# Two transformer blocks on one core: token moments of one layer norm, taken tile by tile

**Profiler page.** How to read it: one execution, slowest core, us unless ns; L and a number is a source line. 1 busy time by engine, 2 the same in 40 slices (tenths; PEclk the granted TensorE clock), 3 DMA queues, 4 the chain that set the end, 5 groups by cost and what they waited for, 6 DMA issues and landing times. The chain is left out here.

```text
span 3127.5 us, 36553 instructions
## 1 busy us (share of the span) xinstructions
PE 2972.3 (95%) x13772; PEld 2311.3 (74%) x13772; DVE 1756.9 (56%) x2902; ACT 1354.5 (43%) x2025; POOL 1090.7 (35%) x538
## 2 busy tenths in 40 slices
PE   6899999999989999999999999999999998999998
PEld 4676677888856667788887777878777886777775
DVE  5577673222246767432213654656677137898996
ACT  4365434223245553422324454323344234676774
POOL 1242344444423324354442654444444431000001
PEclk9999999999999999999998999999999999999999
DMA  6112563433321136384332333723442235899995
GB/s 231 54 61 75 175 203 115 141 132 100 113 91 55 54 108 232 121 319 141 102 114 73 130 125 111 232 84 110 125 121 64 94 108 229 337 392 376 380 392 191
DMA packets 188504, 501.22 MB, mean 160 GB/s; under 512 B 20080, under 2 KB 98032, under 8 KB 172224
## 3 DMA queue, kind: packets, MB, share of 16 engines
q1 hardware_dynamic: 165808, 417.24, 38.6%
q0 software_dynamic: 13200, 49.32, 4.1%
q10 hardware_dynamic: 9344, 32.61, 3.1%
HBM read 463.83 MB, written 35.29 MB: 160 GB/s over the span
## 5 line engine op out<-in xcount | busy, mean ns | idle before, releaser
L3136 POOL TENSOR_TENSOR w_lo<-ring,w_hi 128x1024 fp32r<-128x1024 f32 (+1 forms) x375 | 899.5, 2401 | 1369.8 <-ACT w_hi L1596 1369.6
L752 PE MATMUL banks<-h_lo,w_hi 128*128 128x512 f32 x2104 | 825.9, 393 | 0.0
L1596 ACT ACTIVATE w_hi<-ring 128x1024 fp32r<-128x1024 f32 (+1 forms) x375 | 388.7, 1039 | 542.9 <-DMA ring<-in_w_all 468.9
L751 PE MATMUL banks<-hx_hi,w_hi 128*128 128x512 f32 (+2 forms) x1400 | 589.6, 421 | 12.4 <-DVE tmp L2567 6.1
L753 PE MATMUL banks<-hx_hi,w_lo 128*128 128x512 f32 (+2 forms) x1400 | 552.2, 394 | 0.0
L752 PEld LDWEIGHTS banks<-h_lo,w_hi 128*128 128x128 f32 x2104 | 398.0, 189 | 86.8 <-issue 10.2
L751 PEld LDWEIGHTS banks<-hx_hi,w_hi 128*128 128x128 f32 (+2 forms) x1400 | 265.5, 190 | 127.0 <-issue 56.9
L753 PEld LDWEIGHTS banks<-hx_hi,w_lo 128*128 128x128 f32 (+2 forms) x1400 | 265.0, 189 | 60.6 <-issue 0.2
L751 PE MATMUL banks<-hf_hi,w_hi 128*128 128x512 f32 x704 | 274.7, 390 | 0.8 <-DVE h_lo L2290 0.8
L753 PE MATMUL banks<-hf_hi,w_lo 128*128 128x512 f32 x704 | 274.0, 389 | 0.0
L1691 ACT ACTIVATE sgs<-banks 128x512 f32<-128x512 f32 x76 | 45.5, 598 | 375.4 <-PE banks L753 346.7
(11 more groups left out here) (472 smaller groups left out, 5434.7 us busy)
## 6 DMA issues: line engine op xcount, KB each, us to landing
ring<-in_w_all SPq DMA_DIRECT2D x352, 512.0 KB, 3.8
arena<-in_w_all SPq DMA_DIRECT2D x26, 2048.0 KB, 9.0
arena<-in_w_all SPq DMA_DIRECT2D x100, 512.0 KB, 4.8
ring<-in_w_all SPq DMA_DIRECT2D x46, 1024.0 KB, 7.5
arena<-in_w_all SPq DMA_DIRECT2D x25, 1024.0 KB, 9.1
x<-in_w_all SPq DMA_DIRECT2D x23, 1024.0 KB, 9.2
abuf<-in_w_all SPq DMA_DIRECT2D x32, 512.0 KB, 5.2
routed<-abuf POOLq DMA_DIRECT2D x1, 12288.0 KB, 51.5
```

What stands on the lines that cost most here:

```text
L751: pe.matmul(bank[0:m, :], upper, hi, start=first, stop=False)
L752: pe.matmul(bank[0:m, :], upper, lo, start=False, stop=False)
L1596: act.activation(hi_at(u)[:, 0:n], raw_at(u)[:, 0:n], ACT.Copy).then_inc(w_upper, 1)
L3136: pool.tensor_tensor(lo_at(u)[:, 0:n], raw_at(u)[:, 0:n], hi_at(u)[:, 0:n], ALU.subtract)\
```

**Starting point.**

| what | value |
|---|---|
| time, median of 3 runs | 3143.92 us (3127.96 to 3145.73) |
| profiled execution, span | 3127.5 us (the lowest of the runs, 3127.96 us, lies nearest) |
| TensorE matmul busy | 2972.3 us, 95% |
| VectorE / ScalarE / GpSimd busy | 56% / 43% / 35% |
| granted clock, mean | 0.981 |
| 1620 to 1676 us: TensorE busy, granted clock | 56.00 of 56.00 us, 1.00 |
| 1676 to 1692 us: TensorE busy, granted clock | 12.48 of 16.00 us, 0.68 |
| 1692 to 1706 us: TensorE busy, granted clock | 13.46 of 14.00 us, 0.64 |
| first multiply by the spread root (VectorE) | starts at 1698.26 us |

**Computes.**

```python
def first_block(...):
    for l in range(DEPTH):
        ...
        x = x + gt_f[:, None] * ((jax.nn.silu(gate) * up) @ w_down[l])
    return x

def layer_norm(x, g=None, b=None):
    x32 = x.astype(jnp.float32)
    mu = jnp.mean(x32, axis=-1, keepdims=True)
    xc = x32 - mu
    y = xc * lax.rsqrt(jnp.mean(xc * xc, axis=-1, keepdims=True) + LN_EPS)
    ...

def second_block(x, c, ...):
    ...
        h = layer_norm(x) * (1.0 + sc_m) + sh_m
        mix = hybrid_mixer(h, w_in[l], ...)   # proj = h @ w_in
```

**Patch.** During the last layer's down products, TensorE turns each finished tile of `x` into token layout (four 128 by 128 transposes) and VectorE takes its moments. After the last tile the moments are aggregated; ScalarE takes the root, VectorE the reciprocal and the product of minus mean and reciprocal. TensorE spreads both over the partitions. VectorE multiplies each tile by the root and adds the shift to the even tiles; GpSimd adds it to the odd ones. GpSimd's lowering of weights is divided in two around that. Some semaphores are merged under new names, which is left out below.

```diff
 # TensorE
+            def turn_tile(k):
+
+                taken(pe, LAYER.at("down", "lin", k, LAYERS - 1))
+                if k >= 2:
+                    pe.wait_ge(sem("tile_moments"), k - 1)
                 for t in range(QT):
+                    mm = pe.transpose(sc_b[k % 2][:, t * P:(t + 1) * P], x[:, k, t * P:(t + 1) * P], ident)
+                mm.then_inc(sem("tile_turned"), 1)
...
                     product(at("down", "lin", t), pieces)
+                    if t and layer == LAYERS - 1:
+                        turn_tile(t - 1)
...
-                    a = SECOND.at("ln1", "aux")
-                    pe.wait_ge(sem("added"), 12 * layer + 12)
-                    feature_sum(a, squares[:, 6, :], 0)
-                    taken(pe, at("down", "lin", 7))
-                    feature_sum(a, x[:, 7, :], 1)
+                    turn_tile(7)
...
-            squares_summed("ln1", 0)
-            spread_root(at("ln1", "aux") + 2, 2 * LAYERS)
-            keep_going(2)
+            pe.wait_ge(sem("inverse_known"), 2 * LAYERS + 1)
+            spread_columns(ob, token_moments[:, 3, :]).then_inc(sem("shift_spread"), 1)
+            spread_root(at("ln1", "aux"), 2 * LAYERS, token_moments[:, 2, :])
+            keep_going(2, pt_b[0])
 # ScalarE
-                for k in range(KC):
-                    act.wait_ge(sem("centred"), n * KC + k + 1)
-                    act.activation(merged2[:, k, :], dst[:, k, :], ACT.Square).then_inc(sem("centred_squared"), 1)
-                token_roots(1.0 / D, LN_EPS, at(stage, "aux") + 1)
...
+            act.wait_ge(sem("moments_known"), 1)
+            act.activation(token_moments[:, 2, :], token_moments[:, 1, :], ACT.Sqrt, scale=1.0, bias=LN_EPS)\
+                .then_inc(sem("ln1_root"), 1)
+            upper_to(at("fd", "unit"))
+            act.wait_ge(sem("shift_spread"), 1)
+            act.activation(tmp[:, :], ob, ACT.Copy).then_inc(sem("shift_copied"), 1)
+            act.wait_ge(sem("x_out"), 256)
+            affine(h, SC0, gain_at(0), mod_at(0), sem("h_upper"), hx_hi, True)
 # VectorE
+            def tile_moments(k):
+
+                dve.wait_ge(sem("tile_turned"), k + 1)
+                for t in range(QT):
+                    ins = dve.bn_stats(tile_stats[:, t, 6 * k:6 * k + 6], sc_b[k % 2][:, t * P:(t + 1) * P])
+                ins.then_inc(sem("tile_moments"), 1)
...
+                for t in range(QT):
+                    mine(dve.bn_aggr(token_moments[:, 0:2, t:t + 1].squeeze(2), tile_stats[:, t, :]))
+                dve.sem_inc(sem("moments_known"), 1)
+                dve.wait_ge(sem("ln1_root"), 1)
+                mine(dve.reciprocal(token_moments[:, 2, :], token_moments[:, 2, :]))
+                tell(STT(token_moments[:, 3, :], token_moments[:, 0, :], -1.0, token_moments[:, 2, :], MUL, MUL),
+                     sem("inverse_known"))
                 summed(dve, a)
...
                 for k in range(KC):
...
+                    TT(h[:, k, :], x[:, k, :], aux, MUL).then_inc(sem("multiplied"), 1)
+                    if k % 2 == 0:
+                        if k == 0:
+                            dve.wait_ge(sem("shift_copied"), 1)
+                        dve.wait_ge(sem("multiplied"), k + 1)
+                        TT(h[:, k, :], h[:, k, :], tmp[:, :], ADD).then_inc(sem("scaled"), 1)
+                    if k >= 2:
+                        lower(k - 2)
...
                     residual(at("down", "lin", t), t, mod[:, 40 + t:41 + t])
+                    if t and layer == LAYERS - 1:
+                        tile_moments(t - 1)
+                if layer == LAYERS - 1:
+                    tile_moments(7)
 # GpSimd
+            lower_to(at("fd", "unit"))
+            pool.wait_ge(sem("shift_copied"), 1)
+            for k in range(1, KC, 2):
+                pool.wait_ge(sem("multiplied"), k + 1)
+                pool.tensor_tensor(h[:, k, :], h[:, k, :], tmp[:, :], ALU.add).then_inc(sem("shifted_by_pool"), 1)
             lower_to(u + 2)
```

More of the change, by code:

```diff
@@ L109 @@
 SECOND = Plan([
-    ("ln1", 1, dict(aux=3)),
+    ("ln1", 1, dict(aux=1)),
     ("fd", 1, dict(unit=1, lin=1, aux=2)),
@@ L381, in two_blocks @@
         h_lo = halves("h_lo", "h", 0, KC, SEQ)
+        tile_stats = arena[:, 24 * SEQ:24 * SEQ + QT * KC * 6].rearrange("p (a b) -> p a b", b=KC * 6)
+        token_moments = arena[:, 25 * SEQ:25 * SEQ + 4 * QT].rearrange("p (a b) -> p a b", b=QT)
         hx_hi = halves("hx_hi", "x", 0, KC, SEQ)
@@ L738, in aux_for, with keep_going @@
                     read(pe, a - 1)
-            def keep_going(n):
+            def keep_going(n, bank=ob):
                 for _ in range(n):
-                    pe.matmul(ob, ones, cst[:, 0:SEQ], start=True, stop=True)
+                    pe.matmul(bank, ones, cst[:, 0:SEQ], start=True, stop=True)
             def passes(bank, u, a, m, chunk, first, last):
@@ L818, in column_sum @@
                     mm.then_inc(aux_full, 1)
[L820 to L826, removed]
             def two_sums(a, added, last, all_added, last_made):
@@ L834, in two_sums, with spread_columns, spread_root @@
                 token_sum(last, False, True).then_inc(aux_full, 1)
-            def spread_root(a, n):
+            def spread_columns(bank, columns):
+                for t in range(QT):
+                    mm = pe.matmul(bank[:, t * P:(t + 1) * P], columns[:, t:t + 1].broadcast_to([P, P]), ident,
+                                   start=True, stop=True)
+                return mm
+            def spread_root(a, n, columns=token_root):
                 pe.wait_ge(sem("inverse_known"), n + 1)
                 aux_for(a)
+                spread_columns(aux, columns).then_inc(aux_full, 1)
+            def turn_tile(k):
+                taken(pe, LAYER.at("down", "lin", k, LAYERS - 1))
+                if k >= 2:
+                    pe.wait_ge(sem("tile_moments"), k - 1)
                 for t in range(QT):
-                    mm = pe.matmul(aux[:, t * P:(t + 1) * P], token_root[:, t:t + 1].broadcast_to([P, P]), ident,
-                                   start=True, stop=True)
-                mm.then_inc(aux_full, 1)
+                    mm = pe.transpose(sc_b[k % 2][:, t * P:(t + 1) * P], x[:, k, t * P:(t + 1) * P], ident)
+                mm.then_inc(sem("tile_turned"), 1)
             def aux_product(a, lhsT, rhs, m=P, n=SEQ):
@@ L1123, in _ @@
                 else:
-                    a = SECOND.at("ln1", "aux")
-                    pe.wait_ge(sem("added"), 12 * layer + 12)
-                    feature_sum(a, squares[:, 6, :], 0)
-                    taken(pe, at("down", "lin", 7))
-                    feature_sum(a, x[:, 7, :], 1)
-            at = lambda stage, counter, turn=0: SECOND.at(stage, counter, turn)
-            def squares_summed(stage, n):
-                for k in range(KC):
-                    column_sum(at(stage, "aux") + 1, lambda k: merged2[:, k, :], k,
-                               lambda k: pe.wait_ge(sem("centred_squared"), n * KC + k + 1))
-            squares_summed("ln1", 0)
-            spread_root(at("ln1", "aux") + 2, 2 * LAYERS)
-            keep_going(2)
+                    turn_tile(7)
+            at = lambda stage, counter, turn=0: SECOND.at(stage, counter, turn)
+            pe.wait_ge(sem("inverse_known"), 2 * LAYERS + 1)
+            spread_columns(ob, token_moments[:, 3, :]).then_inc(sem("shift_spread"), 1)
+            spread_root(at("ln1", "aux"), 2 * LAYERS, token_moments[:, 2, :])
+            keep_going(2, pt_b[0])
             side_by_side(at("fd", "lin"), at("fd", "unit"), of_h(lambda k: (sem("h_split"), LAYERS * 2 * KC + k + 1)), (80, P))
@@ L1171, in _ @@
             aux_for(at("fd", "aux"))
-            pe.wait_ge(sem("acs_done"), 1)
+            pe.wait_ge(sem("scanned"), 2)
             for n, src in enumerate((dtT, acs)):
@@ L1288, in _ @@
                     mm = pe.transpose(ob[:, c * P:(c + 1) * P], bmT[:, c * P:(c + 1) * P], ident)
-                mm.then_inc(sem("bt_done"), 1)
+                mm.then_inc(sem("b_turned"), 1)
                 for c in range(QT):
@@ L1292, in _ @@
                                    cmT[:, c * P:(c + 1) * P], start=True, stop=True)
-                mm.then_inc(sem("cb_done"), 1)
+                mm.then_inc(sem("b_turned"), 1)
                 half_of_h(p + 7, u + 7, 1)
                 half_of_h(p + 8, u + 8, 0)
-                pe.wait_ge(sem("btok_done"), i + 1)
+                pe.wait_ge(sem("b_taken"), 2 * i + 1)
                 done(pe, "xd_done", i * 4 + 3)
@@ L1424, in _ @@
                         mm = pe.transpose(bank[:, k * P:(k + 1) * P], hT[:, 4 * half + k, t * P:(t + 1) * P], ident)
-                    mm.then_inc(sem("ht_done"), 1)
+                    mm.then_inc(sem("x_turned"), 1)
             for n in range(2):
@@ L1572, in _ @@
             mine = Steps(act, sem("act_steps"))
-            act.dma_start(csil, cond[:, 0:D]).then_inc(sem("cond_in"), 16)
+            act.dma_start(csil, cond[:, 0:D]).then_inc(c_in, 16)
```

(86 more changed lines are left out.)

**After the run.** The edit hardly moved the run time (+0.22%).

The changed kernel takes 3141.34 us (median, 3132.9 to 3151.39, 20 runs); the one before, in 20 runs, 3134.82 us (3127.96 to 3145.73). The ratio is 1.0022, 95% interval 1.0011 to 1.0032: slower by 3.4 to 10.0 us of 3135, most likely 7. The 3143.92 us given ahead of the prediction were the median of three runs, and 20 put it 9 us lower.

What follows compares the result with a forecast made beforehand. TensorE was taken to bound the last down products, a serial chain what follows. 13 us won are given back by late lowering and lower clock (39 us for 36.0); with 3.5 for transposes, about 6 us slower: 3148 us, range 3130 to 3160.

Steps and rivals of the forecast that it cites:

- The chain gets 13 us shorter: Serial chain after the last down product: first multiply starts at about 9 us instead of 21.9, 13 us won.
- The late lowering gives it back: GpSimd lowers the attention's first unit after its last add (23.3 us), ending at 25.7; the forget/dt product waits for it.
- The product runs slower at first, at a lower clock: Forget/dt product's 48 matmuls on a TensorE that has idled: about 13 us, ending at 39 us where 36.0 stood.
- The transposes are paid between the products: Between the last down products, TensorE has no gap: six groups of four transposes, about 0.6 us each, cost about 3.5.
- The sum: Layer norm ending at 39 us where 36.0 stood, with the transposes: about 6 us slower, 0.2%.
- The time itself: Whole kernel: 3148 us, range 3130 to 3160; chance of within 1% 0.97.
- The way in which the prediction saw it come out no slower: GpSimd keeps pace, TensorE starts at 22 us at full clock, transposes hide: 3139 us; no chance of its own given.

**Why the prediction was right, and where its sizes were off.**

The main cause of the outcome: the change won 13.1 us on the chain from the last residual to the first multiply, and most of it was lost again because GpSimd's lowering of a weight unit (making its low half) was put behind its last add of the shift. With the lowering of the attention's first two units put back ahead of the adds, and nothing else altered, the changed kernel took 3130.55 us instead of 3141.34, ratio to the kernel before 0.9983 (0.9970 to 0.9996), and the bank of the forget/dt product was taken 26.71 us after the last residual instead of 37.95: 11.2 us go by the order alone. With the lowering alone put late, the old kernel took 3150.40 us, ratio 1.0046 (1.0029 to 1.0062). As it stands, the change gives 1.0022 (1.0011 to 1.0032).

A further 3.3 us go to the passes over the tiles, which now hold the adds of the shift: from the first multiply until ScalarE takes the bank, 17.38 us passed with the lowering put ahead (1706.93 less 1689.55), and 14.10 in the old kernel (1712.36 less 1698.26). The transposes between the down products cost 2.9 us more.

- **The chain gets 13 us shorter.** Forecast: the first multiply at about 9 us after the last residual, from 21.9. Measured: 8.83. Right. Its parts: up to the two spreads 5.12 us (1685.85 less 1680.73) where 5.7 were forecast, and the spreads 3.71 where 3.2 to 4 were.
- **The late lowering gives it back.** Forecast: GpSimd's last add of the shift ends at 23.3 us after the last residual, the lowering behind it at 25.7, and the forget/dt product starts then. Measured: 22.77 (1701.85 + 1.65 less 1680.73), and the product at 25.78 after 15.27 us of idle TensorE, ended by that lowering. The mechanism was right; that the time is met within 0.1 us is partly luck, as two errors cancel. The forecast counted sixteen VectorE passes and 2 us of interference with GpSimd up to the last multiply, 13 us; the trace has seventeen passes in 12.22 us (1689.56 to 1701.78), with three adds lengthened by 1.35 us together (1.33, 1.05 and 1.04 us instead of 0.69). And a lowering took about 2.8 us (two in 5.57), not 2.4. The two runs with the lowering moved make the order the cause, not only the last wait: with the early order the product followed the tiles and its bank was taken at 26.71 us instead of 37.95.
- **The product runs slower at first, at a lower clock.** Forecast: the 48 matmuls take about 13 us from a TensorE that has idled, and ScalarE takes their bank at 39. Measured: 12.17 us, bank at 37.95. The direction held, the term was 0.8 us too large: the granted clock was 0.54 over the first 3.5 us and 1.00 after that. In the old kernel with the lowering put late the same matmuls took 13.01 us (1725.06 less 1712.05), so the term isn't the same in every run.
- **The transposes are paid between the products.** Forecast: six groups at about 0.6 us, 3.5 us. Measured: 2.9 us, six times 0.48. The 0.60 us is what four transposes show from start to end; but the next product's first matmul begins already 0.36 us after the first transpose does (1665.09 to 1665.45), and the matmul behind it another 0.32 us later where 0.23 is usual, some 0.1 us more. With the transposes and moments alone in the old kernel the residuals spread by the same 2.89 us, and the layer norm behind stayed as it was.
- **The sum.** Forecast: 3 us in the layer norm and 3.5 for the transposes, about 6 us slower. The trace shows 1.96 and 2.9, 4.9 us in the stage; the runs 3.4 to 10.0, centre 7. Between 4.9 and 7 lies what the runs can't resolve.
- **The time itself.** Forecast 3148 us, measured 3141.34. The 6.7 us between are the starting point: 3148 less the 6 us of the sum is a base of 3142 us, which the prediction doesn't work out; three runs had a median of 3143.92, and 20 runs gave 3134.82. The distance forecast was about right, its base was high. The range, 3130 to 3160 us, holds the old kernel's time as well, so a time inside it says little about the mechanism.

The way in which the prediction saw it come out no slower, TensorE starting at about 22 us at full clock and the transposes hidden, didn't come: it started at 25.78 us, and the transposes cost 2.9. With the lowering put first it started earlier still, at 14.13 us, and it was the order of the program that kept it from that, not GpSimd's pace.

**What to carry to other kernels.**

When a helper engine is given a step of a serial chain, list what else it does in program order behind that step, and who waits for that. Work that is ready early, such as a weight's low half, belongs ahead of the wait. And when a chain gets shorter but the next product starts no sooner, read what ended the product's idle time: here it was one row's bracket, 15.27 us ended by GpSimd's lowering, that named the engine.

**What the runs showed of the hardware that was not expected.**

When GpSimd and VectorE both work on tiles in SBUF, they hold each other up. VectorE's rows in the changed kernel's timeline:

```profile
1690.36 0.69 DVE L2337 TENSOR_TENSOR h<-h,tmp 128x512 f32<-128x512 f32 x1
...
1692.28 1.33 DVE L2337 TENSOR_TENSOR h<-h,tmp 128x512 f32<-128x512 f32 x1
...
1694.73 0.68 DVE L2294 TENSOR_TENSOR h_lo<-h,hx_hi 128x512 fp32r<-128x512 f32 x1
1695.34 0.68 DVE L2332 TENSOR_TENSOR h<-x,banks 128x512 f32<-128x512 f32 x1
...
1705.08 1.72 DVE L2294 TENSOR_TENSOR h_lo<-h,hx_hi 128x512 fp32r<-128x512 f32 x1 [1.04 <-ACT h L1644]
```

The same add takes 0.69 us alone and 1.33 when it begins during an add of GpSimd's (1691.80 to 1693.07). The last low half takes 1.72 us when it begins during GpSimd's two lowerings (1703.46 to 1709.03); with the lowering put ahead, and GpSimd idle, it took 0.69 (at 1705.17). The multiply of 1695.34, with one operand in a PSUM bank, stays at 0.68 us though GpSimd's next add runs from 1694.89 to 1696.54. The Trainium skill, "GPSIMD Engine Reference", section "Specifications", says that GpSimd's SBUF interfaces are shared with VectorE, with contention for VectorE instructions that have two SBUF inputs; the trace agrees, 1.33 and 1.72 against 0.69 us.

In these rows the one that began second is held up. The low half of 1694.73 has two SBUF inputs as well and keeps its 0.68 us: it began before GpSimd's add of 1694.89, and that add took 1.65 us where the one before took 1.27. The second seems to wait until the first has ended, rather than to run at part of its pace. A VectorE pass of 128x16 shows it best, in the old kernel beside a lowering and, third row, in the old kernel with the lowering put late, with GpSimd idle:

```profile
1676.92 2.34 POOL L3136 TENSOR_TENSOR w_lo<-ring,w_hi 128x1024 fp32r<-128x1024 f32 x1 [3.16 <-ACT w_hi L1596]
1677.04 2.26 DVE L2631 TENSOR_TENSOR mod<-arena,vec 128x16 f32<-128x16 f32 x1
...
1678.99 0.17 DVE L2631 TENSOR_TENSOR mod<-arena,vec 128x16 f32<-128x16 f32 x1
```

It takes 0.17 us alone and 2.26 beside the lowering, with which it ends (1679.30 and 1679.26). That it waits is read from such lengths alone; no run here was made to show it.

Where TensorE began after 15.27 us of idling, its matmuls of 512 columns came at first about 0.43 us apart, and then 0.23, as the changed kernel's TensorE timeline shows:

```profile
1706.99 0.63 PE L754 MATMUL banks<-h_lo,w_hi 128*80 128x512 f32 x1
1707.42 0.63 PE L755 MATMUL banks<-hx_hi,w_lo 128*80 128x512 f32 x1
1707.84 0.63 PE L753 MATMUL banks<-hx_hi,w_hi 128*128 128x512 f32 x1
...
1710.35 0.39 PE L754 MATMUL banks<-h_lo,w_hi 128*128 128x512 f32 x1
1710.57 0.40 PE L755 MATMUL banks<-hx_hi,w_lo 128*128 128x512 f32 x1
```

The view by stages of the same kernel (columns: stretch and its length, busy time and count of TensorE's matmuls, its weight loads, VectorE, ScalarE, GpSimd; then granted clock, DMA share, GB/s):

```profile
1706.50:1710.00 3.50, 3.50 (x9) 2.43 (x10) 1.33 (x4) 0.07 (x1) 2.53 (x1) 0.54 0.02 5
1710.00:1719.00 9.00, 9.00 (x41) 6.48 (x39) 0.00 (x0) 0.32 (x1) 0.00 (x0) 1.00 0.00 0
```

The stretch began near the lower of the two levels, 1.2 GHz, and ran at 2.4 GHz after that. The Trainium skill, "TensorE: Matmul & The Clock Gate", section "Wait — 56ns, not 53.3ns?", gives 426.7 ns from start to start for 512 columns on the cold array; the trace agrees with 0.43 us. In the old kernel with the lowering put late, TensorE had idled for 8.52 us; the granted clock was 0.50 over the product's first 3.5 us, and the spacing stayed at 0.43 us for almost 5, so the matmuls took 13.01 us up to the take and here 12.17. With the lowering first, TensorE idled only 3.12 us, the second matmul came 0.27 us after the first, and the granted clock was 1.00 from 1694 to 1707 us: the early order saved the slow start too.

Runs of the same changed kernel differ with the mean clock that TensorE was granted: the four longest (3149.90 to 3151.39 us) had 0.977 or 0.978, the four shortest (3132.90 to 3135.34 us) 0.981 or 0.982. A stage's gain of 5 us is smaller than that spread; it is read from the trace, and needs many runs to show in the time.
